# A mixture-of-experts trunk: expert weights in 14 KB lines through eight slots, gate columns in four banks

### What is the reference?

```python
def moe_swiglu(x2d, w_router, b_router, w_gate, w_up, w_down):
    """Top-2-of-8 SwiGLU experts; exact per-assignment compute via expert-sorted row blocks."""
    ...
    def expert_block(args):
        xb, e = args
        return (jax.nn.silu(xb @ w_gate[e]) * (xb @ w_up[e])) @ w_down[e]
    ...
    rows = out[dest] * sorted_g[:, None]
    return jax.ops.segment_sum(rows, sorted_tok, num_segments=t)
```

### Which lines change?

- A slot is 14 KB per partition (3584 floats, 1.75 MB a unit), there are eight of them instead of fourteen, and an item has 24 units instead of 42. The bytes in flight are the same.
- Gate and up of a small item: one unit is 128 full rows of the matrix, so each line in memory is 14 KB (before 4 KB, and 2 KB in the last chunk). Of a big item: two half rows of 7 KB per partition. Down: 14 KB of consecutive bytes per partition (before 8 KB).
- Hidden columns: a small item keeps all 3584 gate columns (two halves of 1792 in the two halves of the array) in four banks of 448, a big item 1792 of them; SiLU takes them to SBUF, and up goes into the same four banks. All down products of a small item stand at its end, those of a big one behind its four gate and up phases.
- Big items round and split in pieces of 1792 columns (half a unit), 48 an item; the semaphores `firsts_used` and `bank_done` tell of half units and single banks.
- The result of a big item is scattered as float32 by one matmul, where two products of its high and low parts stood.

```diff
CH = 512
-WIDE = 2 * CH
-NC = FE // WIDE + 1
+HF = FE // 2
+WK = HF // P
+BW = HF // 4
...
@@ -68,9 +69,11 @@
 OVER = 5
 ITEMS = NE + OVER
 FILLS = 7
-NI = 42
-PER = {"B": {"units": NI, "split": NI, "big": 1, "small": 0, "silu": 7, "turn": 7, "hts": 0, "low": 7, "landed": 48, "aux": FILLS, "onehot": 1},
-       "S": {"units": NI, "split": 0, "big": 0, "small": 1, "silu": 4, "turn": 4, "hts": 4, "low": 0, "landed": 48, "aux": FILLS, "onehot": 1}}
+NI = 24
+PER = {"B": {"units": NI, "split": 2 * NI, "firsts": NI, "big": 1, "ys": 1, "silu": 8, "turn": 8, "hts": 0, "low": 8, "hid": 12,
+             "landed": 48, "aux": FILLS, "onehot": 1},
+       "S": {"units": NI, "split": 0, "firsts": 0, "big": 0, "ys": 1, "silu": 4, "turn": 4, "hts": 4, "low": 0, "hid": 6,
+             "landed": 48, "aux": FILLS, "onehot": 1}}
 NEG = -1e30
...
         raw = [put(f"raw{i}", [P, UNIT]) for i in range(RAW)]
+        lo = [put(f"lo{i}", [P, UNIT], F32R) for i in range(LO)]
         hi = [put(f"hi{i}", [P, UNIT], F32R) for i in range(HI)]
-        lo = [put(f"lo{i}", [P, UNIT], F32R) for i in range(LO)]
+        ehi = [put(f"ehi{i}", [P, HF], F32R, off=base + 4 * (6 * ESLOT + i * HF)) for i in range(HI)]
+        at[0] = max(at[0], base + 4 * (6 * ESLOT + HI * HF))
         x = put("x", [P, T, D])
         xs_at = at[0]
         xs = put("xs", [P, T, D])
...
-        ring = [put(f"slot{i}", [P, UNIT], off=o) for i, o in enumerate(slot_at)]
-        low_ring = [put(f"slotlo{i}", [P, UNIT], F32R, off=o) for i, o in enumerate(slot_at)]
+        sl = put("sl", [P, HF], off=xs_at)
+        hTh, hTl = (put(n, [P, HF], F32R, off=xs_at + 4 * HF * (k + 1)) for k, n in enumerate(("hTh", "hTl")))
+        hTs, xgs = put("hTs", [P, HF], off=xs_at + 4 * HF), put("xgs", [P, KD, P], off=places["xgh"])
+        assert xs_at + 12 * HF <= xT_at + 8 * KD * S
+        ends = [base + 4 * ESLOT * i for i in range(6)] + [end - 4 * ESLOT * (2 - i) for i in range(2)]
+        slot_at = [ends[i] for i in (0, 1, 6, 7, 2, 3, 4, 5)]
+        ring = [put(f"slot{i}", [P, ESLOT], off=o) for i, o in enumerate(slot_at)]
+        low_ring = [put(f"slotlo{i}", [P, ESLOT], F32R, off=o) for i, o in enumerate(slot_at)]
 
         ps = ctx.enter_context(nc.psum_tensor("ps", [P, 8, CH], F32))
...
+            first_free = ((lo_ready, NPRE - 5), (lo_ready, NPRE - 3), (units_used, first["mlo"] + 1), (units_used, first["mlo"] + 1),
+                          (lo_ready, NPRE - 1), (lo_ready, NPRE), (units_used, NPRE - 1), (units_used, NPRE))
...
-                for u, (kind, c, q) in enumerate(item_units):
+                for u in range(NI):
...
-                    dst = unit_view(ring[s][:], u)
-                    if kind == "down":
-                        r0 = c * WIDE + q * 2 * P
-                        sp.dma_start(dst, ed[e, r0:r0 + 2 * P, :].rearrange("(p k) n -> p k n", k=2)).then_inc(raw_landed[s], 16)
+                        sp.wait_ge(*first_free[s])
+                    if u >= 16:
+                        h, j = (u - 16) // 4, u % 4
+                        src = ed[e, h * HF:(h + 1) * HF, :].rearrange("(p k) n -> p (k n)", k=WK)[:, j * ESLOT:(j + 1) * ESLOT]
+                        sp.dma_start(ring[s][:], src).then_inc(raw_landed[s], 16)
+                    elif kind_of(it) == "B":
+                        h, m, q = u // 8, u // 4 % 2, u % 4
+                        src = (eg, eu)[m][e, 2 * q * P:(2 * q + 2) * P, h * HF:(h + 1) * HF].rearrange("(k p) n -> p k n", p=P)
+                        sp.dma_start(ring[s][:].rearrange("p (k n) -> p k n", k=2), src).then_inc(raw_landed[s], 16)
                     else:
-                        src = eg if kind == "gate" else eu
-                        k, width = (2, WIDE) if c < NC - 1 else (4, CH)
-                        sp.dma_start(dst, src[e, q * k * P:(q + 1) * k * P, c * WIDE:c * WIDE + width].rearrange(
-                            "(k p) n -> p k n", p=P)).then_inc(raw_landed[s], 16)
+                        src = (eg, eu)[u // 8][e, u % 8 * P:(u % 8 + 1) * P, :]
+                        sp.dma_start(ring[s][:], src).then_inc(raw_landed[s], 16)
...
@@ -437,6 +420,13 @@
             tails = sum(pre[v][0] == "tail" for v in range(s, u + 1, RAW))
             eng.wait_ge(raw_landed[s], 16 * (uses + tails))
 
+        def bank_out(eng, it, phase, j, end_unit):
+
+            if j < 3:
+                eng.wait_ge(bank_done, at_start("hid", it)(3 * phase + j + 1))
+            else:
+                eng.wait_ge(units_used, at_start("units", it)(end_unit))
+
         def item_landed(eng, it, u):
 
...
+            def round_piece(it, n):
+                item_landed(act, it, n // 2)
+                if it[0] == 0 and n < HI:
+                    act.wait_ge(units_used, NPRE)
+                elif n >= HI or KINDS[it[0] - 1] == "B":
+                    if (n - HI) % 2:
+                        act.wait_ge(units_used, at_start("units", it)((n - HI) // 2 + 1))
+                    else:
+                        act.wait_ge(firsts_used, at_start("firsts", it)((n - HI) // 2 + 1))
+                act.activation(ehi[n % HI][:], ring[n // 2 % ERAW][:, n % 2 * HF:(n % 2 + 1) * HF], ACT.Copy).then_inc(hi_ready, 1)
...
 
+            def silus(it, phase, end_unit):
+
+                for j in range(4):
+                    bank_out(act, it, phase, j, end_unit)
+                    act.activation(sl[:, j * BW:(j + 1) * BW], ps[:, j, 0:BW], ACT.Silu).then_inc(esilu_ready, 1)
+
             def big_item(it, following, started=0):
...
+                def h_hi(h, n):
+                    act.wait_ge(ehT_raw, turn_at(4 * h + n + 1))
+                    a, b = 4 * n * P, (turns_of(n).stop) * P
+                    act.activation(hTh[:, a:b], ps[:, 6, 0:b - a], ACT.Copy).then_inc(ehTh_ready, 1)
+
                 if it[0]:
                     take_y(KINDS[it[0] - 1], units_at(0))
+                until(9)
+                silus(it, 0, 4)
+                for n, ahead in enumerate((19, 21, 23, 24)):
+                    until(ahead)
+                    h_hi(0, n)
+                until(25)
+                silus(it, 2, 12)
+                until(35)
                 if following == "B":
+                    gather_hi(0, aux_at(6), units_at(16))
+                for n, ahead in enumerate((37, 39, 41, 41)):
+                    until(ahead)
+                    h_hi(1, n)
+                until(43)
                 if following == "B":
+                    gather_hi(1, aux_at(7), units_at(16))
+                until(2 * NI)
...
-                    n = CH if c < NC - 1 else CH // 2
-                    act.wait_ge(ehT_raw, turn_at(c + 1))
-                    act.activation(hTs[:, 0:n], ps[:, 6, 0:n], ACT.Copy).then_inc(hTs_ready, 1)
-
+                units_at, turn_at, aux_at = (at_start(w, it) for w in ("units", "turn", "aux"))
...
+            def hiddens(it, phase, end_unit, silu):
+
+                for j in range(4):
+                    bank_out(dve, it, phase, j, end_unit)
+                    dve.wait_ge(esilu_ready, silu(j + 1))
+                    cols = slice(j * BW, (j + 1) * BW)
+                    dve.tensor_tensor(sl[:, cols], sl[:, cols], ps[:, j, 0:BW], ALU.mult).then_inc(eh_ready, 1)
+
...
                         done[0] += 1
 
+                def h_lo(h, n):
+                    dve.wait_ge(ehTh_ready, low_at(4 * h + n + 1))
+                    a, b = 4 * n * P, (turns_of(n).stop) * P
+                    dve.tensor_tensor(hTl[:, a:b], ps[:, 6, 0:b - a], hTh[:, a:b].bitcast(F32), ALU.subtract).then_inc(ehT_ready, 1)
+
+                for n in range(4):
+                    until(5 + (2, 4, 8, 10)[n])
+                    if it[0]:
+                        add_back(n, aux_at(n + 1), column(it, -1))
+                    elif routing:
+                        routing.pop(0)()
+                until(17)
+                hiddens(it, 1, 8, lambda j: silu_at(j))
+                for n, ahead in enumerate((19, 21, 23, 24)):
+                    until(ahead)
+                    h_lo(0, n)
+                    if routing:
+                        routing.pop(0)()
+                until(27)
+                next_rows(it, following)
+                until(33)
+                hiddens(it, 3, 16, lambda j: silu_at(4 + j))
+                until(35)
                 next_gather(it, 0, following)
+                for n, ahead in enumerate((37, 39, 41, 41)):
+                    until(ahead)
+                    h_lo(1, n)
+                until(43)
                 next_gather(it, 1, following)
+                until(2 * NI)
 
             def small_item(it, following):
 
...
@@ -1743,26 +1710,21 @@
 
             def big_back(bank, t, half):
 
-                for n, part in enumerate((ysbh, ysbl)):
-                    got = pe.matmul(ps[:, bank, :], ST[:, t * P:(t + 1) * P], part[:, half * CH:(half + 1) * CH],
-                                    start=n == 0, stop=n == 1, skip_group_check=True)
-                return got
```

(269 more changed lines are left out.)

163 lines of the change are left out of this document (26 added, 137 removed).

### Where does the old version spend its time?

One profiled execution on the slowest core, in us unless ns is written; L12 is line 12 of the kernel. 1 busy time (PEld: TensorE's weight loads), 2 busy tenths in 40 slices (PEclk: granted clock), 3 DMA queues, 4 the chain that ended last, 5 costly groups with the idle time before them and its releaser, 6 DMA issues.

```text
span 1346.7 us, 16662 instructions
## 1 busy us (share of the span) xinstructions
PE 1263.8 (94%) x6806; PEld 868.4 (64%) x6806; DVE 636.3 (47%) x729; ACT 533.5 (40%) x581; POOL 35.9 (3%) x89
## 2 busy tenths in 40 slices
PE   8998999999987999999989999999999999888877
PEld 8975999988875877773447785346788343233223
DVE  4474545454776579961048883017887101000101
ACT  5455444443777376640046662025675000000000
POOL 1012000000130000000000000000000000000000
PEclk9999999999999999999999999999999999999999
DMA  9640455544421779999999999999999999999997
GB/s 347 221 148 24 144 186 188 188 160 147 159 94 36 309 287 341 341 325 406 408 410 413 407 396 367 411 408 411 414 408 357 407 409 410 412 406 414 413 409 288
DMA packets 116364, 418.44 MB, mean 311 GB/s; under 512 B 8257, under 2 KB 13889, under 8 KB 101953
## 3 DMA queue, kind: packets, MB, share of 16 engines
q1 hardware_dynamic: 114544, 417.23, 80.8%
q10 hardware_dynamic: 1744, 0.16, 0.1%
HBM read 416.31 MB, written 1.05 MB: 310 GB/s over the span
## 4 chain that ended last, share of the span: by engine, by line
PE 66%; DMA 15%; DVE 9%; ACT 5%; SPq 3%; issue 2%; DVEq 0%; POOL 0%; ACTq 0%
PE ps L1389 16%; PE ps L1390 15%; PE ps L1391 15%; PE ps L1880 10%; DMA slot<-e_gate 8%; DMA slot<-e_down 7%; PE ps L1895 4%; DVE slotlo L834 3%; SPq L412 2%; PE ps L1739 1%; ACT hi L469 1%; SPq L416 1%; DVE lo L829 1%; ACT hi L463 1%; PE ps L1754 1%
## 5 line engine op out<-in xcount | busy, mean ns | idle before, releaser
L834 DVE TENSOR_TENSOR slotlo<-slot,hi 128x2048 fp32r<-128x2048 f32 x126 | 286.4, 2290 | 54.0 <-ACT hi L469 53.5
L469 ACT ACTIVATE hi<-slot 128x2048 fp32r<-128x2048 f32 x126 | 241.0, 1918 | 101.5 <-PE ps L1391 97.6
L1880 PE MATMUL ps<-slot,xgs 128*64 128x512 f32 (+1 forms) x1280 | 258.5, 545 | 22.3 <-DMA slot<-e_up 11.2
L829 DVE TENSOR_TENSOR lo<-raw,hi 128x2048 fp32r<-128x2048 f32 (+2 forms) x63 | 137.7, 2189 | 140.2 <-ACT hi L463 140.2
L1880 PEld LDWEIGHTS ps<-slot,xgs 128*64 128x64 f32 x1280 | 86.0, 136 | 175.7 <-issue 117.0
L463 ACT ACTIVATE hi<-raw 128x2048 fp32r<-128x2048 f32 (+2 forms) x63 | 115.1, 1830 | 135.4 <-PE ps L1391 134.8
L1389 PE MATMUL ps<-hi,xgh 128*128 128x512 f32 x336 | 137.4, 409 | 16.3 <-DVE slotlo L834 13.8
L787 ACT ACTIVATE hTs<-ps 128x512 f32<-128x512 f32 (+1 forms) x20 | 10.9, 544 | 336.0 <-PE ps L1864 336.0
L1895 PE MATMUL ps<-slot,hTs 128*64 128x512 f32 x560 | 128.2, 598 | 10.5 <-DMA slot<-e_down 10.2
L1389 PE MATMUL ps<-xTh,hi 128*128 128x256 f32 x480 | 136.0, 283 | 0.5 <-DVE xTl L851 0.5
L1390 PE MATMUL ps<-xTl,hi 128*128 128x256 f32 x480 | 135.8, 283 | 0.0
(11 more groups left out here) (272 smaller groups left out, 1542.5 us busy)
## 6 DMA issues: line engine op xcount, KB each, us to landing
slot<-e_gate SPq DMA_DIRECT2D x112, 1024.0 KB, 17.8
slot<-e_up SPq DMA_DIRECT2D x112, 1024.0 KB, 14.8
slot<-e_down SPq DMA_DIRECT2D x112, 1024.0 KB, 15.4
raw<-w_qkv SPq DMA_DIRECT2D x12, 1024.0 KB, 13.3
raw<-w_down SPq DMA_DIRECT2D x11, 1024.0 KB, 5.0
raw<-w_gate SPq DMA_DIRECT2D x10, 1024.0 KB, 5.1
raw<-w_up SPq DMA_DIRECT2D x10, 1024.0 KB, 5.0
raw<-w_sbo SPq DMA_DIRECT2D x4, 1024.0 KB, 5.0
```

What stands on the lines that cost most here:

```text
L469: act.activation(hi[u % HI][:], ring[u % ERAW][:], ACT.Copy).then_inc(hi_ready, 1)
L829: dve.tensor_tensor(lo[n % LO][:, 0:floats], raw[n % RAW][:, 0:floats], hi[n % HI][:, 0:floats].bitcast(F32), ALU.subtract).then_inc(lo_re ...
L834: dve.tensor_tensor(low_ring[u % ERAW][:], ring[u % ERAW][:], hi[u % HI][:].bitcast(F32), ALU.subtract).then_inc(lo_ready, 1)
L1880: got = pe.matmul(ps[side(m), 2 * n + c % 2, 0:width], xgs[:, k, 0:HALF], w[:, kk, m * width:(m + 1) * width], start=k == 0, stop=k == KD ...
```

### How fast was the old version?

| what | value |
| --- | --- |
| median of 3 runs | 1351.86 us (1349.7 to 1352.0) |
| the profiled execution's own time | 1348.48 us |
| its span in the profile | 1346.7 us |
| TensorE busy | 1263.8 us (94%) |
| VectorE busy | 636.3 us (47%) |
| ScalarE busy | 533.5 us (40%) |
| moved by DMA | 418.44 MB in 116364 packets |
| expert weight requests | 336 of 1 MB, 14.8 to 17.8 us to landing (medians by matrix) |

### Did it help?

| | before | after |
| --- | --- | --- |
| median | 1351.93 us (1349.7 to 1352.06, 4 runs) | 1435.41 us (1433.18 to 1438.55, 4 runs) |
| span in the profile | 1346.7 us | 1436.6 us |

The account below looks back on a forecast made before the run. The prediction took DMA to bound the loop outside the big items' ends, with big items nearer TensorE's limit. 1352 - 10 (after the last big item) - 2 (before that) + 1 (last unit) = 1341 us, range 1324 to 1357.

Parts of the forecast that it names:

- 3 us of new gaps per big item: Big items: gate and up share four banks and ScalarE rounds one piece ahead before its SiLUs, costing 3 us each.
- The strongest way to end slower: Big items: rounding chains gap at each bank turn by 5 us more per item, 15 us in all, ending near 1356 us.
- 6 us of starvation at each of two big starts: Starts of two big items: TensorE idle for want of data, 6 us each, counted as a gain from faster lines.
- about 6 us from earlier data in the first big item: First big item: data arriving earlier gains about 6 us, part of 18 us set against 16 us of costs.
- the rates: DMA loads: about 9 ns a line plus its bytes, giving 428 GB/s with 14 KB lines and 421 with 7 KB.
- The last three small items: After the last big item: some 118 MB to come, 286 us become 276, minus 10 us.
- the larger last unit: End of the kernel: the last unit is 1.75 MB, so the end lies 1 us later.
- Its matmul columns stay equal; 72 more, shorter matmuls cost almost nothing: TensorE in each big item: equal matmul columns, and 72 more, shorter matmuls at almost no cost.
- The scatter as one float32 product: Scatters after a big item: two single-pass matmuls become one like the pair of 1.12 us, about 2.5 us an item.

### Why was the prediction wrong?

1. What was forecast: 1341 us, faster, with a range of 1324 to 1357. What came: 1435.41 us against 1351.93. The main cause is the order of work inside ScalarE and VectorE. In a big item both wait for TensorE's transposes, matmul banks and gathers with a single rounded piece in TensorE's hand (2.4 us of matmuls), and then need 4.3 us for the next. Rounding and splitting two pieces ahead at each of these places, with nothing else changed, brought the changed kernel to 1373.14 us: 62 of the 84 us. Moving VectorE's add-backs of the scattered results earlier as well brought it to 1361.11 us: 12 more, 74 in all. They had stood too late: VectorE split seven pieces before it emptied the first scatter's bank, and TensorE waited 4.6 us for that bank in each of two big items. Taking one unit of lookahead from the kernel before cost that one 55 us (in one run).

2. The step that failed is the term "3 us of new gaps per big item". It was mis-sized: a big item grew by 28 to 30 us. The prediction saw that ScalarE rounds one piece ahead before its SiLUs, and counted it as a small leak. It did not set the 4.3 us of the rounding chain against the 2.4 us of one piece, and it did not count the places: the same lookahead stands at eight turns, two rounds of SiLU, two of multiplies, and at the gathers. In the second big item fourteen waits for low parts made 21.3 us and one for an add-back 4.6 us, 27.4 us with a last one of 1.5; before, the waits there were 6.4 us. (Both sums hold the wait ahead of the item's first matmul, 4.4 us after and 3.2 before.) The strongest way to end slower that the prediction named, rounding chains that gap at each bank turn, was the right mechanism; it was priced at 5 us an item and 1356 us in all, with the same sum left undone. The late add-backs it did not have at all.

3. The clock added to it. The granted clock was 0.94 in the second big item, 0.97 before: half-speed stretches that come after waits. At 808.4 to 811.8 us TensorE was busy for 1.59 of 3.40 us, and the next stretch went at 0.50, the lower of its two levels (1.2 GHz):

```profile
808.40:811.80 3.40, 1.59 (x8) 1.14 (x7) 3.31 (x2) 3.23 (x3) 0.00 (x0) 0.99 0.95 405
811.80:815.20 3.40, 3.40 (x12) 2.95 (x11) 0.92 (x2) 0.64 (x1) 0.00 (x0) 0.50 0.18 72
```

   From the two clocks that is 0.06 x 164.3 - 0.03 x 134.4, by estimate about 6 us of full speed lost in this item. With the 20 us by which TensorE's idle time inside it grew (3.2 to 22.9 us) it makes up 26 of its 30 us. The wait inside the first of these two stretches was 1.81 us, for VectorE. The Trainium skill (TensorE: Matmul & The Clock Gate, "HAM oscillation") tells of a kernel whose waits for DMA between bursts of matmuls, about 3 to 5 us each, throttle the engine again each time. The trace agrees that the lower clock comes back behind repeated waits; the wait here was shorter than those.

4. "6 us of starvation at each of two big starts" was to come back with faster lines, and did not. Before, TensorE was idle for 6.2 us between 900 and 950 us, where the third big item starts, and these were two things. 3.0 us stood before the item's first piece, and there data was part of it: ScalarE's first rounding (904.50 us) had waited for a weight unit. After the change 4.4 us lie between the last small matmul and the first big one. The data is there, but ScalarE's copy of the last result (717.21 us at the second big item) now stands ahead of the first rounding (717.81 us), where the kernel before had rounded two units ahead of that copy (904.50 and 907.06 us, the copy at 908.88 us). The other 3.1 us stood behind the first scatter, where VectorE had no unit split ahead: the same shortage of lookahead, in the kernel before. The row was read as a want of data, and half of it was a sample of what the change would do everywhere. The "about 6 us from earlier data in the first big item" did not come either: even with two pieces ahead and the add-backs moved that item started 2.6 us later and took 133.5 us against 129.7.

5. What held: the rates. 14 KB lines took a median of 536 ns each on one of 16 DMA engines (428 GB/s; forecast 428), 7 KB lines 273 ns (420 GB/s; forecast 421). The last three small items took 5.5 us less, where 10 were forecast: right in kind, half in size. In their middle the rate is what the sum asked for, 411 GB/s before and 427 after:

```profile
1055.00:1300.00 245.00, 218.65 (x1030) 74.70 (x1026) 20.25 (x46) 12.06 (x22) 0.00 (x0) 1.00 1.02 411
1150.00:1390.00 240.00, 214.68 (x1044) 78.72 (x1042) 19.11 (x44) 11.42 (x22) 0.00 (x0) 1.00 1.01 427
```

   Part of the missing 4.5 us lies at the end. Before the final weight matmul the DMA share was 0.15 over 9.4 us, that is 8.0 us with the 16 DMA engines idle on average, where it had been 0.43 over 9.5 us, or 5.4 us; 1 us was forecast for the larger last unit. How the rest divides was not tried. The Trainium skill (DMA: Bandwidth & Descriptors, "Where 436 GB/s comes from") puts the ceiling of the SBUF ports at 435 GB/s, and the share of an HBM stack that falls to each of two cores at about 358. Over 50 us at a time the trace never went above 427 GB/s, which agrees with the first; it lies above the second, in a program that runs on one core alone.

6. "Its matmul columns stay equal; 72 more, shorter matmuls cost almost nothing" held nearly: with two pieces ahead, the add-backs moved and 72 more matmuls the big items took 133.5 to 138.2 us, and TensorE was busy for 2.1 to 3.4 us more in each, at a clock within 0.02 of the one before. In the second of them 3.8 us are waits at shared banks. The scatter as one float32 product, forecast at 2.5 us an item, is in the 1.7 and 1.8 us by which TensorE's work in a small item behind a big one grew (82.7 and 82.6 us before, 84.4 after).

What stays open: the last 9.5 us (1361.11 against a median of 1351.65 us that the kernel before took beside it). With the order mended the kernel is still 1.0062 times the one before (1.0045 to 1.0079). By the stretches of the two profiled executions, whose spans lie 14.7 us apart, +2.9 to +4.2 us lie in each big item, +3.1 and +3.3 us in the small items between them, +2.6 us ahead of the loop and -5.3 us in the last three. In the small items 1.8 us of it is TensorE's work and 1.3 to 1.5 us the longer wait ahead of the next big item's first piece. Which part of the big items' share is the shared banks was read from the waits (2.1 and 1.7 us) and not tried alone.

### What carries over to other kernels?

Where three engines hand pieces on in program order, lookahead is a number to be computed: the chain that starts when the waiting engine is let go (here 0.6 + 1.7 + 2.0 us) must be shorter than what the consumer has in hand (pieces ahead x 2.4 us). When pieces get smaller, raise the count at each place where an engine turns away from the stream, and move the waits that stand too late as well. An idle time in the tuned kernel deserves its releaser before it is booked as a want of data: 3.1 of its 6.2 us were already this one.

### What did the hardware show unexpectedly?

The third big item after the change had five half-speed stretches of 3.4 us, the one before had one of 6.8 us; three of the five came behind waits of at most 1.9 us, with no longer one near. A load stream of 14 KB lines from HBM kept 426 to 427 GB/s over 50 us at a time, with the DMA share at 1.01.
